# Stick-breaking sums over the logits, a finer fill of the attention steps, and rearranged norms and blocks

## The edit

- Stick-breaking: GpSimd writes its sum over the logits, which have three homes; the suffix sums have two.
- Fill: projections are woven in by eighths of a piece and end at step 32; the first output blocks follow from step 33, four per group in place of five, and four per group are left for after the steps.
- The gate piece has 12 columns in use of 128. The low remainder of those columns is copied into unused columns of the high part, and the separate low matmuls are left out; the transposition that follows adds the two.
- The compression's blocks: high and low lie side by side in one stationary operand of 128 columns, two matmuls per row instead of three; the two halves are added in the turn that follows.
- Layer norm: ScalarE rounds the next weight pieces, VectorE takes only the remainders, in another order; the sum over the last tile is issued ahead of that of the others.

```diff
 def ring_slot(u):
     if u in STICKS:
-        return 1 + (u - STICKS.start) % (RING - 1)
-    return (0, 3, 1, 2)[(u - STICKS.stop) % RING]
+        return (u - STICKS.start) % 2
+    return (3, 0, 1, 2)[(u - STICKS.stop) % RING]
+def logits_slot(u):
+    return (RING, 2, 3)[(u - STICKS.start) % 3]
...
-THIRD_STEP = [2 * x for x in range(8)] + [16 + x * 8 // 11 for x in range(11)] + [24 + x * 15 // 11 for x in range(11)]
+FILL_STEP = spread_over((2, 2, 2, 2, 2, 2, 0, 2, 2, 2, 0, 3, 2, 2, 0, 3,
+                         4, 4, 4, 4, 4, 4, 3, 4, 4, 4, 2, 2, 2, 2, 2, 2, 1), 0)
-OUT_A, OUT_B = 5, 3
+OUT_A, OUT_B = 4, 4
-HALF_STEP = [40 + y * 11 // 14 for y in range(2 * NC)]
+OUT_STEP = spread_over((2, 0, 2, 2, 2, 2, 2, 2, 2, 1, 2, 2, 2, 1, 2, 2, 2, 2), 33)
...
             def first_groups(n, rnd, gp, banks, folded=None):
                         pe.matmul(bank[:, :], wH[:, j, w], opH[:, k, :], start=k == 0, stop=False)
-                        pe.matmul(bank[:, :], wL[:, j, w], opH[:, k, :], start=False, stop=False)
+                        if j != folded:
+                            pe.matmul(bank[:, :], wL[:, j, w], opH[:, k, :], start=False, stop=False)
...
             def layer_norm(m, rnd, gp):
+                settle(pe, (evacuated[1], gp + NC // 2))
+                pe.matmul(scp[0][:, :], ones, xT[:, NC - 1, :], start=True, stop=False)
                 settle(pe, (ln_stat_ready, m + 1))
-                pe.matmul(scp[0][:, :], ones, stat, start=True, stop=False)
-                settle(pe, (evacuated[1], gp + NC // 2))
-                pe.matmul(scp[0][:, :], ones, xT[:, NC - 1, :], start=False, stop=True).then_inc(ln_summed, 1)
+                pe.matmul(scp[0][:, :], ones, stat, start=False, stop=True).then_inc(ln_summed, 1)
...
                 def compress(n):
-                        pe.matmul(to, flatH[:, b], wH[:, slot, w], start=l == 0, stop=False)
-                        pe.matmul(to, flatH[:, b], wL[:, slot, w], start=False, stop=False)
-                        mm = pe.matmul(to, flatL[:, b], wH[:, slot, w], start=False, stop=l == CMP_LEN - 1)
+                        pe.matmul(to, blk[:, l, :], wH[:, slot, w], start=l == 0, stop=False)
+                        mm = pe.matmul(to, blk[:, l, :], wL[:, slot, w], start=False, stop=l == CMP_LEN - 1)
...
             def centred_squares(m, gp, rounds):
+                def next_high(d):
+                    rnd, slot = rounds + d // SLOTS, d % SLOTS
+                    act.wait_ge(w_loaded[slot], rnd * 16 + 32)
+                    act.wait_ge(pieces_done, rnd * SLOTS + (slot + 1))
+                    copy(wH[:, slot, :], wraw[:, slot, :]).then_inc(next_rounded, 1)
...
             def add_centred(rounds, m, scale):
                 for d in range(NC):
                     add_tile(rounds, d // SLOTS, d % SLOTS, scale)
-                    if d < NC - 1:
-                        high_part(rounds + d // SLOTS, d % SLOTS)
-                    if 3 <= d < NC - 1:
-                        add_square(m, d)
-                    if d < NC - 1:
-                        low_part(d % SLOTS)
+                    if d >= 3:
+                        add_square(m, d - 1)
+                    if d < NC - 2 and d != 2:
+                        next_low(d)
                 add_square(m, NC - 1, ln_total)
+                next_low(NC - 2)
...
                 dve.wait_ge(mean_squared, m + 1)
-                centre(0)
                 dve.wait_ge(ln_var, m + 1)
                 dve.scalar_tensor_tensor(variance, scp[1][:, :], 1.0 / D_MODEL, variance, ALU.mult, ALU.subtract
                                          ).then_inc(var_ready, 1)
-                for k in (1, 2):
+                for k in range(3):
                     centre(k)
...
                 for u in STICKS:
                     t = ring[:, 2 * SLOT_OF[u]:2 * SLOT_OF[u] + 2, 0:tiles_of(UNITS[u])]
-                    pool.tensor_tensor(t, t, logits_of(u)[:, :, 0:tiles_of(UNITS[u])], ALU.add).then_inc(sb_arg, 1)
+                    z = logits_of(u)[:, :, 0:tiles_of(UNITS[u])]
+                    pool.tensor_tensor(z, t, z, ALU.add).then_inc(sb_arg, 1)
```

More of the change, by code:

```diff
@@ L131 @@
 STATS = 8
+GATE_LOW = 32
 A_ORDER = ("c s w g p0 p1 C0 C1 v0 C2 C3 q0 C4 C5 k0 C6 C7 v1 "
@@ L174, in ring_slot, with spread_over @@
     if u in STICKS:
-        return 1 + (u - STICKS.start) % (RING - 1)
-    return (0, 3, 1, 2)[(u - STICKS.stop) % RING]
+        return (u - STICKS.start) % 2
+    return (3, 0, 1, 2)[(u - STICKS.stop) % RING]
+def logits_slot(u):
+    return (RING, 2, 3)[(u - STICKS.start) % 3]
 SLOT_OF = [ring_slot(u) for u in range(N_UNITS)]
-HELD_BY = [max([v for v in range(u) if SLOT_OF[v] == SLOT_OF[u]], default=None) for u in range(N_UNITS)]
-LOGITS_HELD = max(u for u in range(STICKS.start) if SLOT_OF[u] == 0)
-THIRD_STEP = [2 * x for x in range(8)] + [16 + x * 8 // 11 for x in range(11)] + [24 + x * 15 // 11 for x in range(11)]
-assert len(THIRD_STEP) == 3 * len(STREAM)
-PIECE_STEP = {name: THIRD_STEP[3 * n + 2] for n, name in enumerate(STREAM)}
+READ_BY = [logits_slot(u) if u in STICKS else SLOT_OF[u] for u in range(N_UNITS)]
+HELD_BY = [max([v for v in range(u) if READ_BY[v] == READ_BY[u]], default=None) for u in range(N_UNITS)]
+SUMS_HELD_BY = [max([v for v in range(u) if v not in STICKS and SLOT_OF[v] == SLOT_OF[u]], default=None)
+                if u in STICKS[0:2] else None for u in range(N_UNITS)]
+ADDED_BY = [max([v for v in STICKS if SLOT_OF[v] == SLOT_OF[u]], default=None)
+            if u in range(STICKS.stop, STICKS.stop + RING) else None for u in range(N_UNITS)]
+def spread_over(counts, first):
+    return [first + i for i, n in enumerate(counts) for _ in range(n)]
+FILL_STEP = spread_over((2, 2, 2, 2, 2, 2, 0, 2, 2, 2, 0, 3, 2, 2, 0, 3,
+                         4, 4, 4, 4, 4, 4, 3, 4, 4, 4, 2, 2, 2, 2, 2, 2, 1), 0)
+assert len(FILL_STEP) == NC * len(STREAM)
+PIECE_STEP = {name: FILL_STEP[NC * n + NC - 1] for n, name in enumerate(STREAM)}
 MIX_ORDER = CHUNK
-OUT_A, OUT_B = 5, 3
+OUT_A, OUT_B = 4, 4
 assert OUT_A + OUT_B == NC
-HALF_STEP = [40 + y * 11 // 14 for y in range(2 * NC)]
-def half_from(y):
-    return y // 2 * OUT_A + (3 if y % 2 else 0)
+OUT_STEP = spread_over((2, 0, 2, 2, 2, 2, 2, 2, 2, 1, 2, 2, 2, 1, 2, 2, 2, 2), 33)
+assert len(OUT_STEP) == OUT_A * NC
 def closes_piece(y):
-    return half_from(y + 1) // NC > half_from(y) // NC
-HIGH_STEP = [37, 37, 38, 38, 39, 47, 47]
-LOW_STEP = [38, 38, 39, 39, 39, 47, 48]
+    return (y + 1) % NC == 0
+HIGH_STEP = [31, 31, 31, 32, 39, 47, 47]
+LOW_STEP = [31, 32, 32, 33, 40, 47, 48]
 MAPS1 = NORMS1 = TRS1 = 2 * N_UNITS
@@ L342, in emit, with weights_of @@
         t5_nsa = mixT[:, 0:4, :]
-        logits = [score, pair_bias[:, :, 0:SEQ]]
+        logits = {2: ring[:, 4:6, :], 3: ring[:, 6:8, :], RING: pair_bias[:, :, 0:SEQ]}
         def logits_of(u):
-            return logits[(u - FIRST[2]) % 2]
+            return logits[logits_slot(u)]
+        def weights_of(u):
+            if u in STICKS:
+                return logits_of(u)
+            return ring[:, 2 * SLOT_OF[u]:2 * SLOT_OF[u] + 2, :]
         def na_qkv(pair):
@@ L681, in open_piece, with piece, pieces @@
                     return A_AT[name] % SLOTS, acc[m % 2][:, :]
-                def piece(name):
+                def piece(name, cuts=(2, 5, NC - 1)):
                     slot, to = open_piece(name)
-                    for k in range(NC):
-                        mm = three(to, slot, slice(k * P, (k + 1) * P), k, k == 0, k == NC - 1)
-                        if k == NC - 1:
+                    order = MIX_ORDER if name == STREAM[-1] else range(NC)
+                    for n, k in enumerate(order):
+                        mm = three(to, slot, slice(k * P, (k + 1) * P), k, n == 0, n == NC - 1)
+                        if n == NC - 1:
                             mm.then_inc(pieces_done, 1)
-                        if k in (2, 5, NC - 1):
+                        elif name == STREAM[-1] and n == OUT_A - 1:
+                            mm.then_inc(half_streamed, 1)
+                        if n in cuts:
                             yield
-                def pieces(names):
+                def pieces(names, cuts=(2, 5, NC - 1)):
                     for name in names:
-                        yield from piece(name)
+                        yield from piece(name, cuts)
                 def landed(name):
@@ L733, in attention @@
                     mm.then_inc(ns_turned, 1)
+                for t in range(NT):
+                    for first in (0, GATE_LOW):
+                        mm = pe.matmul(outp[:, t * P:t * P + 3 * HEADS], side[:, 3, t * P:(t + 1) * P],
+                                       ident[:, first:first + 3 * HEADS], start=first == 0, stop=first > 0)
+                mm.then_inc(ns_turned, 1)
                 pe.wait_ge(blocks_ready, layer + 1)
@@ L747, in attention @@
                 for h in range(2):
```

(56 more changed lines are left out.)

70 lines of the change are left out of this document (36 added, 34 removed).

## What the kernel has to compute

```python
def stick_breaking_attention(q, k, v):            # one of the four kinds
    z = einsum('bhqd,bhkd->bhqk', qb, k) * scale
    log_keep = where(mask, -softplus(z), 0.0)
    suffix = lax.cumsum(log_keep, axis=3, reverse=True) - log_keep
    a = where(mask, exp(jax.nn.log_sigmoid(z) + suffix), 0.0)
    return einsum('bhqk,bhkd->bhqd', a, v)

def compress(t, pos, w1, w2):                     # in nsa_attention, for keys and values
    blocks = t[:, cmp_idx] + pos                  # 31 blocks of 32 rows
    return gelu(blocks.reshape(b, n_cmp, CMP_LEN * d) @ w1) @ w2

for layer in range(2):                            # first block
    h = _rmsnorm(x, norm_attn[layer])
    proj = h @ w_in[layer]                        # q, k, v of each kind; gates of nsa (12 columns)
    mixed = concatenate([o_sb, o_mb, o_ns, o_df])
    x = x + mixed @ w_out[layer]
    x = x + square(relu(_rmsnorm(x) @ w_up)) @ w_down
for l in range(2):                                # second block
    x = layer_norm(ALPHA * x + 0.5 * swiglu(x, ...))
    x = layer_norm(ALPHA * x + y @ w_out[l])
    x = layer_norm(ALPHA * x + 0.5 * swiglu(x, ...))
```

## Baseline

| | |
|---|---|
| median of 3 runs (lowest, highest) | 3338.0 us (3335.15, 3344.61) |
| the profiled execution's own time | 3341.03 us |
| its span | 3338.9 us |
| TensorE matmul busy | 3242.0 us (97%) |
| VectorE busy | 2038.1 us (61%) |
| ScalarE busy | 714.0 us (21%) |
| GpSimd busy | 287.9 us (9%) |
| mean granted TensorE clock | 0.987 |
| chain that ended last | PE 88%, DVE 5%, DVE queue 2%, issue 2%, ACT 1%, DMA 1% |

### One profiled run, no edit

The page is one execution under the profiler, slowest core; times in us unless marked ns, Lnnn a source line. Parts: engine busy times, 40 slices in busy tenths (PEclk is TensorE's granted clock), DMA queues, the critical chain, the costliest instruction groups (busy, mean ns, idle before and its releaser), DMA issues.

```text
span 3338.9 us, 43045 instructions
## 1 busy us (share of the span) xinstructions
PE 3242.0 (97%) x14632; PEld 2560.8 (77%) x14632; DVE 2038.1 (61%) x3157; ACT 714.0 (21%) x1419; POOL 287.9 (9%) x228
## 2 busy tenths in 40 slices
PE   8989999999989999999999999999999999999998
PEld 7655788877557888888886778888788876778886
DVE  5666655555776555654458776455744577774547
ACT  4565200014654000100003321000200024320002
POOL 0110100020101000200002510000100014200001
PEclk9999999999989999999999999999999999999999
DMA  6211222224112322222222122322222222222222
GB/s 227 84 51 51 92 95 94 100 71 152 39 51 73 101 95 95 94 96 96 99 85 96 66 70 101 101 95 88 90 95 101 91 73 96 69 92 97 94 95 69
DMA packets 86891, 302.10 MB, mean 90 GB/s; under 512 B 9387, under 2 KB 10155, under 8 KB 86488
## 3 DMA queue, kind: packets, MB, share of 16 engines
q1 hardware_dynamic: 81300, 287.68, 25.7%
q10 hardware_dynamic: 5444, 12.52, 1.1%
HBM read 298.03 MB, written 6.06 MB: 91 GB/s over the span
## 4 chain that ended last, share of the span: by engine, by line
PE 88%; DVE 5%; DVEq 2%; issue 2%; ACT 1%; DMA 1%; POOL 0%; ACTq 0%; POOLq 0%; SPq 0%
PE acc L567 19%; PE acc L568 19%; PE acc L569 19%; PE acc L669 3%; PE acc L670 2%; PE acc L671 2%; PE acc L916 2%; PE acc L918 2%; PE acc L917 2%; PE score L811 2%; PE outp L849 1%; PE trans L823 1%; DVEq L1595 1%; PE acc L597 1%; PE acc L602 1%
## 5 line engine op out<-in xcount | busy, mean ns | idle before, releaser
L1552 DVE TENSOR_TENSOR wL<-wraw,wH 128x1024 fp32r<-128x1024 f32 x459 | 590.2, 1286 | 36.7 <-issue 2.6
L567 PE MATMUL acc<-opH,wH 128*128 128x512 f32 x1280 | 498.0, 389 | 0.0
L568 PE MATMUL acc<-opL,wH 128*128 128x512 f32 x1280 | 498.0, 389 | 0.0
L569 PE MATMUL acc<-opH,wL 128*128 128x512 f32 x1280 | 498.0, 389 | 0.0
L568 PE MATMUL acc<-hidL,wH 128*128 128x512 f32 x1072 | 417.1, 389 | 0.0
L567 PE MATMUL acc<-hidH,wH 128*128 128x512 f32 x1072 | 417.1, 389 | 0.0
L569 PE MATMUL acc<-hidH,wL 128*128 128x512 f32 x1072 | 417.1, 389 | 0.0
L1547 DVE CAST wH<-wraw 128x1024 fp32r<-128x1024 f32 x417 | 291.4, 699 | 130.7 <-PE acc L569 120.6
L1439 ACT ACTIVATE big<-acc 128x512 f32<-128x512 f32 x84 | 50.5, 601 | 1172.9 <-PE acc L569 1170.2
L567 PEld LDWEIGHTS acc<-opH,wH 128*128 128x128 f32 x1280 | 240.3, 188 | 49.8
L569 PEld LDWEIGHTS acc<-opH,wL 128*128 128x128 f32 x1280 | 240.3, 188 | 49.8
(11 more groups left out here) (333 smaller groups left out, 5036.4 us busy)
## 6 DMA issues: line engine op xcount, KB each, us to landing
wraw<-in_weights SPq DMA_DIRECT2D x507, 512.0 KB, 3.3
wraw<-in_weights SPq DMA_DIRECT2D x32, 384.0 KB, 3.0
big<-bias_scratch ACTq DMA_DIRECT2D x10, 512.0 KB, 3.5
big<-in_par ACTq DMA_DIRECT2D x2, 1536.0 KB, 8.1
bias_scratch<-bias_rows SPq DMA_DIRECT2D x8, 320.0 KB, 6.3
big<-in_x SPq DMA_DIRECT2D x4, 512.0 KB, 8.3
mixT<-bias_scratch ACTq DMA_DIRECT2D x2, 1024.0 KB, 10.7
out_x<-big SPq DMA_DIRECT2D x8, 256.0 KB, 2.3
```

What stands on the lines that cost most here:

```text
L567: pe.matmul(accum[:, :], wH[:, slot, w], hi[:, k, :], start=k == 0, stop=False)
L568: pe.matmul(accum[:, :], wH[:, slot, w], lo[:, k, :], start=False, stop=False)
L569: mm = pe.matmul(accum[:, :], wL[:, slot, w], hi[:, k, :], start=False, stop=k == n - 1)
L1552: dve.tensor_tensor(wL[:, slot, :], wraw[:, slot, :], wH[:, slot, :].bitcast(F32), ALU.subtract).then_inc(split_done, 1)
```

## Forecast, written ahead of the run

TensorE was taken as the engine that counts. About 10 us for matmuls removed less small additions, 10 for layer norms and 17 for attention came off 3338, giving 3301 us, range 3282 to 3320.

## On the chip

The kernel now needs 1.6% less time.

The changed kernel takes 3286.3 us (median of 4 runs, 3284.34 to 3286.42) against 3338.8 us (also of 4, 3335.15 to 3344.61): a ratio of 0.9841, 95% interval 0.9825 to 0.9856, 52.5 us less. The profiled execution's span went from 3338.9 to 3282.3 us, 56.6 us less: 4 us more than the medians differ, since the profiled execution of the kernel before was one of its longer ones and that of the changed kernel its shortest.

What follows compares the result with a forecast made beforehand.

Steps and rivals of the forecast that it cites:

- The term for attention: Attention stretches of both layers: finer fill, three logit homes and the 4/4 output split give 17 us back.
- the gate: Gate piece before the compression: eight 512-column matmuls fewer per layer, 16 x 0.227 = 3.6 us.
- The gain per layer norm: Last group of the four norms behind a six-tile down product: 2.4 us each, about 10 us in all.
- idle time and lowered clock as the two sources: Attention, two layers: of 47 us idle and about 28 us of lower clock, 17 us come back, half from each.
- the finer fill moves matmuls, it removes none: Attention steps: weaving projections in finer takes away no matmul; 17 us expected back from idle time and clock.
- the 18.0 us that TensorE waited for the stick-breaking exponentials: Attention: named as a TensorE wait; three logit homes let VectorE add the mask without waiting for GpSimd.
- the additions of out groups: Attention: TensorE waits 7.1 us for VectorE's additions; the 4/4 split gives VectorE 12 matmuls (2.7 us) per late group.
- Blocks: Compression's blocks: 32 256-column matmuls fewer per layer, 64 x 0.113 = 7.2 us.
- small additions: Gate and blocks: added small copies and 12-column matmuls cost some 1 us.
- VectorE was behind: Norm's last group: TensorE finished about 1775.2, but the last tile's addition began at 1777.95, after VectorE's other work.
- all of the earlier start is on the path: Norms behind a six-tile down product: the addition begins about 2.4 us sooner and that counts in full, four times.
- The other side: Diff and moba units: late steps too thin, TensorE idles, clock falls; 20 us per layer lost, 3341 us; slower 0.02.

## Review

### Why the prediction was right, and where its steps were off

The prediction was 3301 us, range 3282 to 3320, faster with a chance of 0.93; 3286.3 us lies inside. The direction and most of the stretches were as named, but the mechanisms were not right throughout, and the number holds because the range reached 18 us to either side: 37 us less were expected, and 52.5 came. The term for attention was less than half of what came (17 us, measured 37.6); the gate brought 1 us in place of some 3; the gain per layer norm was mis-sized and came out in the sum by luck; and the MLP's 3.2 us had no term.

**The main cause.** The kernel became 52.5 us faster chiefly because the projection and output matmuls that fill the attention steps were placed anew: with the whole old schedule put back alone (thirds of a piece at the old steps, output groups of five and three blocks) the kernel took 3317.2 us, 30.9 of the 52.5 us (27.7 by the ratios to the kernel before), and its trace had lost 34.0 us, all in the two attention stretches. With the projections at the new places but in thirds of a piece it took 3300.1 us, so 13.8 of the 30.9 us (11.0 by the ratios) hang on the even grain. The other 17 us lie in the places and the split; these two were not separated: four-block groups at the old steps took 3326.1 us, slower than five-block groups there, since TensorE then waited 7.2 us in one layer's last eight units for VectorE to empty banks. What the change names first, GpSimd's sum over the logits with three homes, is worth 5 to 9 us: with it undone alone the kernel took 3293.1 us, 6.8 us more (4.7 by the ratios, 9.1 in the trace's attention stretches).

**Attention, expected back: 17 us; measured 37.6.** This is the term that was most off. The prediction took idle time and lowered clock as the two sources, half from each, and gave 17 us of about 75. Both sources gave more than that: in the first layer idle time fell by 10.3 us (22.2 to 11.9), and the clock's cost by 6.7 (12.0 to 5.3). The step that was mis-sized is "the finer fill moves matmuls, it removes none", read as if moving them gave little. Moved into steps where TensorE had stood idle they were as good as free: the nsa and stick-breaking units took 24 more matmuls in 1.7 us less, and the tail behind the last values took 8 more in 0.5 us more.

The waits were named only in part as well. The prediction looked to the 18.0 us that TensorE waited for the stick-breaking exponentials. In all 13.3 us of them are still there, 8.6 of them under another name: the copy that empties a projection bank stands behind the exponential in ScalarE's order, and TensorE now waits for that bank. The homes have the larger part in what went: the wait is 16.5 us with the homes undone alone, 13.9 us with the whole old schedule and the new homes. What the schedule shortened is a wait that the prediction did not name, that of the score products for VectorE to read earlier scores, from 9.6 to 3.6 us (9.4 with the whole old schedule put back, 3.5 with the homes undone), and one that it named, for the additions of out groups, from 7.1 to 2.6 us (6.8 with the old schedule).

Idle time and clock went together, but not wait by wait. Behind a 4.3 us wait of TensorE in the changed kernel matmuls start 0.43 us apart in place of 0.23, and the moba units, which lost 2.6 us of idle time in the first layer (5.0 to 2.4), went from a clock of 0.94 to 1.00. Yet in the kernel before the same 2.48 us wait was followed by a clock of 0.69 over 3 us in the first layer and of 1.00 in the second. So some us of what one trace shows for the clock can be chance. The gain as a whole is not: the mean clock was 0.986 to 0.989 in 20 executions of the kernel before and 0.994 or 0.995 in the four of the changed one.

**Blocks, expected 7.2 us; measured 7.5.** Compression took 28.0 us a layer before and 24.3 after: 32 matmuls of 256 columns fewer, 0.12 us each. Of these 7.5 us 6.8 arrived at the first scores (63.3 us from the first compression matmul before, 59.9 after).

**Gate, expected 3.6 us less a part of 1 us for small additions; measured about 1 us.** From the norm's first keep-warm matmul to the first compression matmul the first layer took 37.4 us before and with the low matmuls put back, and 36.9 us in all six traces of kernels with them left out, otherwise different; in the second layer the same code took 45.0 to 45.8 us, too wide a spread to show 0.5 us. The step priced the small matmuls too low: a call of 12 columns shows as two matmuls of 0.106 us, and the turn of the gates went from 0.35 to 1.70 us, which takes 1.35 of the 1.8 us saved per layer.

**Layer norms, expected 9.6 us; measured 7.8.** The first half of the mechanism was as said: VectorE was behind, and the last tile's addition now starts 0.43 us behind the start of the group's last matmul, where it was 3.19. From there to the next product the three inner norms behind a six-tile down product went from 10.4, 12.8 and 12.0 us to 8.9 each, and the last one to the kernel's end from 25.9 to 24.4. The step that failed is that all of the earlier start is on the path: the addition came 2.8 us sooner, and where the clock had been full only 1.5 us of it arrived (10.4 to 8.9, 25.9 to 24.4). The other two norms gained 3.9 and 3.1 us, since in the kernel before their matmuls ran over 8 us at a granted clock of 0.69 and 0.81 (1.5 + 8 x 0.31 = 4.0, 1.5 + 8 x 0.19 = 3.0). So the 10.1 us of the four agree with the 9.6 expected by luck. And the two norms behind the output product went from 7.7 to 8.9 us, which no term had. Their rows, timeline of the kernel before:

```profile
1987.14 0.39 PE L625 MATMUL acc<-centre,share 128*128 128x512 f32 x1
1987.37 1.02 PE L645 MATMUL score<-rows,const 128*128 128x512 f32 x2
1988.40 1.10 PE L647 MATMUL score<-xT,const 128*128 128x512 f32 x2
1988.93 1.03 PE L632 MATMUL spare<-wH 128*128 128x512 f32 x2
```

and of the changed kernel:

```profile
1936.52 0.39 PE L642 MATMUL acc<-centre,share 128*128 128x512 f32 x1
1937.78 1.10 PE L662 MATMUL score<-xT,const 128*128 128x512 f32 x2 [0.87 <-DVE xT L2065]
1938.71 1.02 PE L664 MATMUL score<-rows,const 128*128 128x512 f32 x2
1939.17 1.03 PE L649 MATMUL spare<-wH 128*128 128x512 f32 x2
```

Before, the sum over the other tiles (`rows`) ran while VectorE added the last tile, for nothing; now it comes behind the last tile's sum, and the keep-warm matmul that follows starts 2.65 us behind the group's last matmul in place of 1.79. The same order accounts for the 1.2 us by which the other four gained less than the addition's 2.8 us. That the order costs 1.2 us per norm is read from the traces; no kernel was run with the order alone, or the norms alone, put back.

**The other side,** a fill too thin in the late steps, did not come: the moba units ran at a clock of 1.00 with 40.7 us.

**The MLP,** 1.6 us a layer, had no term. It is clock: before, the first 10 us of its matmuls had a granted clock of 0.83, in both layers; after, 1.00 (10 x 0.17 = 1.7 us). The wait in front of it, for the last addition of the output product, went from 1.9 to 0.7 us, but that this is the reason is not shown: with the whole old schedule put back the wait was 1.9 us again and the clock stayed at 1.00, in both layers. The reason is open.

### What to carry to other kernels

Where one engine is filled from a stream of independent work between dependent steps, price a move by the idle time at both ends: work put where the engine stood idle was as good as free here (24 matmuls more in 1.7 us less), the 38 matmuls taken from the last units were worth more than their own time (14.3 us, where 38 x 0.227 is 8.6), and an even grain brought 13.8 us without moving any work far. Before a wait is called gone, look for it under another name: when the order of issue changes, the same late result can hold the engine at another instruction, so add up the rows that end at the same producer. Before leaving matmuls out, price what then has to add the parts: a 12-column float32 call cost 0.21 us, since two weight loads stand behind it, and the 0.227 us matmul that was left out is hardly dearer. Put the sum whose input is ready first ahead of the one that waits (the other order went with 1.2 us per layer norm here); a new order of issue should be read at every place that shares the code.

### What the runs showed of the hardware that had not been expected

- Fewer matmuls can take longer: 228 took 59.2 us (clock 0.88) where 239 took 55.0 (0.94) and 201 took 40.7 (1.00). The waits and the lower clock came together over such stretches.
- The same instructions at the same place took 62.6 and 59.5 us in the two layers of one execution, at clocks of 0.86 and 0.94 (diff units, with the gate's matmuls put back). What decides between them is open.
- Waits of the same length were followed by either clock: a 1.9 us wait in front of the MLP by 0.83 over 10 us in the kernel before and by 1.00 with the old schedule put back into the changed kernel, a 2.48 us wait by 0.69 over 3 us in one layer and by 1.00 in the other.
- A float32 matmul call of 12 columns shows as two matmuls, 0.106 us each on average over 16, so a small one is far from free.
